# A two-layer transformer block on one core: squares of a head's norm on ScalarE, and the second output projection begun in halves of its rows

## The diff under test

In the attention, ScalarE squares each block's output, scaled as in its copy, straight from PSUM and accumulates the sum in the instruction; VectorE no longer squares and reduces a head's output. In the second layer, the splits of feature blocks 4 to 7 stand four places apart instead of three and those of 0, 1 and 2 follow the last place of the sticks. The first columns of the output projection take the weight rows in the order 2, 3, 0, 1 (pooling first) and are computed in two parts per row block: part 0 (pooling rows, 12 matmuls) of row block 0 ahead of the weighing and turn of place 97, those of 1 to 4 behind the sticks, then part 1 and the rest in turns.

```diff
--- before.py
+++ after.py
@@ -349,7 +349,9 @@
         plan += [("T", "w_in_2", j, 1024 + 512 * n) for n in range(2) for j in range(4)]
         for h in range(4):
             plan += [("F", "w_in_2", 512 + 128 * h), ("F", "w_in_2", 128 * h)]
-        plan += [("T", "w_out_2", j, 512 * n) for n in range(2) for j in range(4)]
+
+        OUT2_ROWS = ((2, 3, 0, 1), (0, 1, 2, 3))
+        plan += [("T", "w_out_2", j, 512 * n) for n in range(2) for j in OUT2_ROWS[n]]
         plan += ffn_plan(2)
         unit = {key: m for m, key in enumerate(plan)}
         raw_units = [m for m, key in enumerate(plan) if key[0] != "S"]
@@ -525,7 +527,8 @@
             if used:
                 mm.also(("used", m))
 
-        def pe_gemm_t(G, key, units, a_h, a_l, tb, used, wide=512, part=None):
+        def pe_gemm_t(G, key, units, a_h, a_l, tb, used, wide=512, part=None, rows=None):
+
 
             if part != 1:
                 G.open(key)
@@ -540,7 +543,7 @@
                 if isinstance(a_h, list):
                     xa, xb_ = [side[k][:, tb // 4, 128 * (tb % 4):128 * (tb % 4) + 128] for side in (a_h, a_l)]
                 else:
-                    o = 1024 * k + 128 * tb
+                    o = 1024 * (k if rows is None else per * rows[k // per] + k % per) + 128 * tb
                     xa, xb_ = a_h[:, o:o + 128], a_l[:, o:o + 128]
                 pe.i.matmul(bank[:, 0:wide], xa, h[:, c:c + wide], start=k == 0, stop=False)
                 pe.i.matmul(bank[:, 0:wide], xa, l[:, c:c + wide], start=False, stop=False)
@@ -1397,8 +1400,11 @@
             for k in range(4):
                 act.wait_ge(*stage_out[k].after(("v", CV0 + 4 + k)))
             act.wait_ge(*osb_out[g % 2].after(("b", g - 2)))
-            act.i.activation(osb[g % 2][:, 128 * i:128 * i + 128], uses.held[tile][:, 0:128], ACT.Copy,
-                             scale=small((t, "rc"), 2)[:, 0:1]).then_inc(*av.frees(uses, tile))
+            bank, rc = uses.held[tile], small((t, "rc"), 2)[:, 0:1]
+            act.i.activation(osb[g % 2][:, 128 * i:128 * i + 128], bank[:, 0:128], ACT.Copy, scale=rc).then_inc(*av.up())
+            act.wait_ge(*av.now())
+            act.i.activation(junk_a[:, 0:128], bank[:, 0:128], ACT.Square, scale=rc,
+                             accum_out=small(("subln", g), 24)[:, i:i + 1]).then_inc(*av.frees(uses, tile))
 
         def dve_outputs(t):
             kind, g, i = events[t]
@@ -1412,14 +1418,10 @@
                                 rc.unsqueeze(2).broadcast_to([128, 2, 64]), ALU.mult).then_inc(*dv.frees(uses, tile))
 
 
+
         def dve_subln(h):
-            ss, ob = small(("subln", h), 24), osb[h % 2]
+            ss = small(("subln", h), 24)
             dve.wait_ge(*av.after((place_of["b", h, 7], "out")))
-            dve.wait_ge(*dv.now())
-            dve.i.tensor_tensor(tcum[:, :], ob[:, :], ob[:, :], ALU.mult).then_inc(*dv.up())
-            dve.wait_ge(*dv.now())
-            dve.i.tensor_reduce(ss[:, 0:8], tcum.rearrange("p (n c) -> p n c", n=8), AX.X, ALU.add).then_inc(*dv.up())
-            dve.wait_ge(*dv.now())
             dve.i.tensor_scalar(ss[:, 0:8], ss[:, 0:8], 1.0 / 128, LN_EPS, ALU.mult, ALU.add).then_inc(*dv.up(("subln_var", h)))
 
         def act_subln(h):
@@ -1554,7 +1556,7 @@
         out_units = {}
         for w in ("w_out", "w_out_2"):
             for n in range(2):
-                out_units[w, n] = [unit["T", w, j, 512 * n] for j in range(4)]
+                out_units[w, n] = [unit["T", w, j, 512 * n] for j in (OUT2_ROWS[n] if w == "w_out_2" else range(4))]
 
         def pe_mix(first, last=None):
             for tb in range(first, first + 1 if last is None else last):
@@ -2526,7 +2528,8 @@
                     act.i.activation(yh[:, o:o + 512], uses.held[tile][:, :], ACT.Copy).then_inc(*av.up(tile))
 
 
-        split_at = {3 * PER_PAIR + 2 + 3 * n: k for n, k in enumerate((4, 5, 6, 7, 0, 1, 2))}
+
+        split_at = {3 * PER_PAIR + 2 + 4 * n: k for n, k in enumerate((4, 5, 6, 7))}
 
         def act_split(k):
             src = res[:, 1024 * k:1024 * k + 1024]
@@ -2544,6 +2547,8 @@
                 if what == "qk":
                     pe_project2(t, n, half)
                 else:
+                    if t == N_PIECE + 1:
+                        pe_out2_part(0, 0)
                     pe_stick(t)
 
         def act_sticks():
@@ -2555,6 +2560,8 @@
                     act_last_outputs(t)
                     if t in split_at:
                         act_split(split_at[t])
+            for k in range(3):
+                act_split(k)
 
         def dve_sticks():
             for what, t, n, half in stick_order():
@@ -2570,6 +2577,8 @@
                 else:
                     if t in split_at:
                         pool_split(split_at[t])
+            for k in range(3):
+                pool_split(k)
 
         def sp_sticks():
             for h in range(4):
@@ -2596,14 +2605,29 @@
             pe.wait_ge(*dv.after(("mod3", tb)))
             pe_turn(X["r"], "x3", tb, xb[tb % 4])
 
+
+
+        def pe_out2_part(part, tb):
+            pe.wait_ge(*po.after(("split", 2 if part else 7)))
+            if part:
+                pe.wait_ge(*dv.after(("sticko", 3, 0)))
+            pe_gemm_t(G["r"], ("out2", 0, tb), out_units["w_out_2", 0], yh, yl, tb, used=tb == 7, part=part, rows=OUT2_ROWS[0])
+
+        def out2_parts():
+            yield from ((0, tb) for tb in range(1, 5))
+            yield 1, 0
+            for tb in range(5, 8):
+                yield 1, tb - 4
+                yield 0, tb
+            yield from ((1, tb) for tb in range(4, 8))
+
         def pe_out2():
-            pe.wait_ge(*po.after(("split", 2)))
-            pe.wait_ge(*dv.after(("sticko", 3, 0)))
-            for n in range(2):
-                for tb in range(8):
-                    pe_gemm_t(G["r"], ("out2", n, tb), out_units["w_out_2", n], yh, yl, tb, used=tb == 7)
-                    if n and tb >= 4:
-                        pe_norm3(tb - 4)
+            for part, tb in out2_parts():
+                pe_out2_part(part, tb)
+            for tb in range(8):
+                pe_gemm_t(G["r"], ("out2", 1, tb), out_units["w_out_2", 1], yh, yl, tb, used=tb == 7)
+                if tb >= 4:
+                    pe_norm3(tb - 4)
 
 
 
@@ -2779,7 +2803,7 @@
             pe_pooling()
             G["r"], X["r"], Z["r"], O["r"] = ring(banks[0]), ring(*banks[1:3]), ring(*banks[3:6]), ring(*banks[6:8])
             pe_sticks()
-            G["r"], X["r"] = ring(*banks[0:5]), ring(*banks[5:8])
+            G["r"], X["r"] = ring(*banks[1:5], banks[0]), ring(*banks[5:8])
             pe_out2()
             pe_ffn(2, {("gate", 0): [lambda: pe_norm3(4)], ("up", 0): [lambda: pe_norm3(5)], ("gate", 1): [lambda: pe_norm3(6)],
                        ("up", 1): [lambda: pe_norm3(7)]}, nothing)
```

## The computation

```python
# first layer, diff_attention: 4 heads, 8 blocks of 128 queries, output width 128 per head
p = jax.nn.softmax(logits, axis=-1)
attn = p[:, :, 0] - lam * p[:, :, 1]
o = einsum('bhts,bshe->bthe', attn, v)
o = rms_norm(o, subln_g) * (1.0 - lam_init)      # mean of squares over the 128 of a head
...
# second layer
attn = stick_breaking_attention(q, k, v)          # 8 heads of 64, 512 columns
pool = pooling_mixer(u, w_pool, pool_scale)       # 512 columns
mix = jnp.concatenate([attn, pool], axis=-1) @ w_out
x = x + gate_m * rmsnorm(mix, g_mix_post)
h = rmsnorm(x, g_ffn_pre) * (1.0 + scale_f) + shift_f
```

## Where the time went without the edit

| | |
|---|---|
| time, median of 3 | 2539.69 us (2534.55 to 2541.43) |
| the profiled execution | 2536.39 us, span 2534.4 us |
| TensorE busy | 2403.1 us (95%) |
| VectorE busy | 1491.6 us (59%) |
| ScalarE busy | 944.3 us (37%) |
| GpSimd busy | 688.5 us (27%) |
| 1720 to 1730 us (sticks), of 10 us | TensorE 7.42, VectorE 9.48, ScalarE 7.42, GpSimd 3.03 |
| 385 to 570 us (attention and its end), of 185 us | TensorE 162.37, VectorE 133.06, ScalarE 125.14 |
| 490 to 500 / 500 to 510 / 510 to 520 us, ScalarE of 10 us | 8.76 / 8.43 / 7.93 |
| ScalarE's accumulator read (L1330, attention), x84 | 190 ns each |

### Profiler output for the unedited kernel

One profiled execution on the slowest core, in us unless ns is written; L12 is line 12 of the kernel. 1 busy time (PEld: TensorE's weight loads), 2 busy tenths in 40 slices (PEclk: granted clock), 3 DMA queues, 4 the chain that ended last, 5 costly groups with the idle time before them and its releaser, 6 DMA issues.

```text
span 2534.4 us, 31471 instructions
## 1 busy us (share of the span) xinstructions
PE 2403.1 (95%) x12119; PEld 1944.2 (77%) x12119; DVE 1491.6 (59%) x2500; ACT 944.3 (37%) x1762; POOL 688.5 (27%) x389
## 2 busy tenths in 40 slices
PE   8999968889999999999999989888989999999998
PEld 6678857777887777778887866666868888888887
DVE  3588998762766777753239037775476555544225
ACT  3467836661223232222113225553433233332112
POOL 3022210001135445542223211012224444442220
PEclk9999978999999999999999999998989999999999
DMA  5026441224215455454222210001332222233233
GB/s 173 9 64 195 161 156 56 96 66 147 103 56 154 154 158 158 146 202 166 91 100 75 75 42 18 26 18 67 100 94 73 84 75 92 84 133 117 100 108 116
DMA packets 216860, 260.00 MB, mean 103 GB/s; under 512 B 16364, under 2 KB 145916, under 8 KB 216712
## 3 DMA queue, kind: packets, MB, share of 16 engines
q1 hardware_dynamic: 216712, 258.00, 31.0%
HBM read 198.14 MB, written 59.82 MB: 102 GB/s over the span
## 4 chain that ended last, share of the span: by engine, by line
PE 55%; DVE 8%; DMA 2%; ACT 1%; issue 1%; POOL 1%; POOLq 0%; SPq 0%; DVEq 0%; ACTq 0%
PE bank L545 8%; PE bank L546 8%; PE bank L547 8%; PE bank L1878 7%; PE bank L1879 7%; PE bank L1880 7%; DVE rest L2498 3%; PE bank L521 2%; PE bank L523 2%; PE bank L522 2%; DMA early<-in_w_cond 1%; DVE took L2503 1%; DVE macc L1675 1%; POOL wl L502 1%; PE bank L2426 1%
## 5 line engine op out<-in xcount | busy, mean ns | idle before, releaser
L502 POOL TENSOR_TENSOR wl<-raw,wh 128x1024 fp32r<-128x1024 f32 x117 | 296.5, 2550 | 1338.8 <-ACT wh L485 1318.8
L545 PE MATMUL bank<-wh,yh 128*128 128x512 f32 x768 | 301.6, 393 | 3.7 <-POOL wl L502 1.7
L546 PE MATMUL bank<-wl,yh 128*128 128x512 f32 x768 | 299.5, 390 | 0.0
L547 PE MATMUL bank<-wh,yl 128*128 128x512 f32 x768 | 299.5, 390 | 0.0
L485 ACT ACTIVATE wh<-raw 128x1024 fp32r<-128x1024 f32 x117 | 123.2, 1057 | 311.0 <-PE bank L547 292.1
L497 POOL TENSOR_TENSOR wl<-res,wh 128x512 fp32r<-128x512 f32 x144 | 198.4, 1400 | 147.0 <-ACT wh L482 126.7
L1878 PE MATMUL bank<-yh,wh 128*128 128x512 f32 x576 | 225.2, 391 | 0.0
L1880 PE MATMUL bank<-yh,wl 128*128 128x512 f32 x576 | 224.1, 389 | 0.0
L1879 PE MATMUL bank<-yl,wh 128*128 128x512 f32 x576 | 224.1, 389 | 0.0
L497 POOL TENSOR_TENSOR wl<-raw,wh 128x512 fp32r<-128x512 f32 x108 | 156.3, 1461 | 232.1 <-ACT wh L482 232.1
L2077 DVE TENSOR_TENSOR res<-bank,res 128x512 f32<-128x512 f32 x96 | 65.6, 690 | 192.2 <-PE bank L547 192.2
(11 more groups left out here) (343 smaller groups left out, 5395.9 us busy)
## 6 DMA issues: line engine op xcount, KB each, us to landing
early<-in_w_cond SPq DMA_DIRECT2D x96, 256.0 KB, 3.0
raw<-in_w_gu SPq DMA_DIRECT2D x44, 512.0 KB, 4.2
raw<-in_w_down SPq DMA_DIRECT2D x44, 512.0 KB, 3.6
raw<-in_w_in SPq DMA_DIRECT2D x40, 512.0 KB, 4.1
qk_d<-res SPq DMA_DIRECT2D x36, 512.0 KB, 4.2
raw<-in_w_gate SPq DMA_DIRECT2D x22, 512.0 KB, 4.1
raw<-in_w_up SPq DMA_DIRECT2D x22, 512.0 KB, 4.3
res<-in_x SPq DMA_DIRECT2D x16, 512.0 KB, 10.0
```

The lines of the kernel that those rows point to most:

```text
L502: pool.i.tensor_tensor(wl[n % NU][:, :], raw_of(u)[:, :], wh[n % NU][:, :].bitcast(F32), ALU.subtract).then_inc(*po.up(("wl", u)))
L545: pe.i.matmul(bank[:, 0:wide], xa, h[:, c:c + wide], start=k == 0, stop=False)
L546: pe.i.matmul(bank[:, 0:wide], xa, l[:, c:c + wide], start=False, stop=False)
L547: last = pe.i.matmul(bank[:, 0:wide], xb_, h[:, c:c + wide], start=False, stop=k == nk - 1)
```

## On the chip

The edit hardly moved the run time (-0.36%).

The changed kernel took 2527.02 us (median of 6, 2521.8 to 2531.45), the kernel before 2535.85 us in the same session (median of 6). The ratio is 0.9964, 95% interval 0.9949 to 0.9979: 9.1 us faster, between 5.3 and 12.9 us by that interval (the two medians lie 8.8 us apart). The profiled execution took 2526.95 us against 2536.39 us.

A forecast was written before the change was run, and what follows sets the result against it. The prediction took VectorE as the bound in the sticks, with TensorE and ScalarE close behind. The second layer's net -5.5 us and an attention cancelling within 4 us gave 2534 us, range 2527 to 2542.

The forecast's parts named there:

- Hold-ups of VectorE: In the sticks' loop, three splits leave, so VectorE gains about 6 us, of which 4.2 us arrive before the last logits.
- Start of the remaining projection: At the end of the sticks, it starts about 1742.4 instead of 1746.65 us, 2.7 us of work done: 7 us gained.
- Late weights: At the output projection's second columns, weights split by ScalarE arrive later relative to their use: about 1.5 us given back.
- The sum of the second layer: Sticks and output projection together, after earlier projection start and later weights: net -5.5 us.
- The attention: VectorE loses 9.8 us of squares, ScalarE gets 17 us and has about 46 us idle: cancels within 4 us.
- way to the other side: In the attention, later PSUM bank release stalls TensorE 0.5 us in most of 32 events; with late weight split, about 2549 us.
- most likely within 0.3%: Verdict on the whole kernel's time: chance 0.48 within 0.3%, against 0.39 faster and 0.13 slower.

## Afterwards

### Why the prediction had most of the mechanism and too small a gain

**The main cause.** The gain that the runs show comes from the second layer, and from two things that need each other. From the first logits of the sticks to the last matmul the kernel takes 1013.7 to 1014.8 us with the change (five traces of the changed second layer) and 1019.9 to 1022.5 us without it (four traces): 6.5 us less between the two first traces, 6.7 us between the means. Three GpSimd subtractions left the loop in which VectorE is the bound. The first to the last logits took 229.4 to 229.7 us in those five traces, and 233.6 or 233.7 us in four of the five traces with all seven splits in the loop (236.7 us in the fifth). The output projection has work that needs none of the three, so TensorE went on at once. With the splits moved and the projection left whole the kernel was 5.3 us slower (ratio 1.0021, 1.001 to 1.0031); TensorE waited 8.66 us for GpSimd in its trace. With the halves alone and the splits in the loop it was 2.0 us faster (0.9992, 0.9981 to 1.0003). With both, and the squares left on VectorE, it was 4.3 us faster (0.9983, 0.9971 to 0.9994) and 6.9 us faster (0.9973, 0.9964 to 0.9983) in two batches. The four splits that stay in the loop also moved from every third to every fourth place; no run separates that from the three that left.

**Hold-ups of VectorE, 4.2 us expected ahead of the last logits:** right. The sticks' logits took 4.1 us less. In the loop seven hold-ups became four; a scan beside a subtraction still took 3.28 us and alone 1.22 us. In the Trainium skill, "SBUF — State Buffer", section "SBUF: two separate sides", the port pair that VectorE and GpSimd share is an exclusive lock for a whole instruction, taken by a VectorE operation with two SBUF inputs against a GpSimd operation that reads SBUF. By that rule, as an estimate from the trace's durations, a scan started 0.36 us after a subtraction of 2.65 us should take 2.29 + 1.22 = 3.5 us. The trace of the kernel before had 3.38 us, and agrees within 0.13 us.

**Start of the remaining projection, 7 us earlier with half a block done:** right. The prediction had it at 1742.4 us instead of 1746.65 us with 2.7 us done; it started at 1739.04 us in a trace that was 2.8 us ahead when the sticks began, which is 1741.8 us. The half took 2.8 us (1733.85 to 1736.69 us). No wait for the moved splits arose.

**Late weights, 1.5 us given back:** right. TensorE waited 0.20 + 0.71 + 0.71 = 1.6 us for split weights at the second columns, against 0.33 us before.

**The sum of the second layer, 5.5 us gained:** right for the stretch it was made for, 5.7 us up to the norms, and 1.0 to 1.2 us too small for the whole part, 6.5 us between the two first traces and 6.7 us between the means. It left out the norms: their transposes took 57.9 instead of 58.6 us. That goes with the clock. At a granted clock of 0.91 they took 57.8 to 58.0 us (five traces, all of kernels with the projection in halves), at 0.88 58.2 to 58.8 us (the other six, one of them of the changed kernel).

**The attention, set to nothing because VectorE's relief and ScalarE's new work cancel, within 4 us:** the times bear out the cancelling, but not the reason given, ScalarE's idle time. That reason also read the profile too low: ScalarE was idle for 185 - 125.14 = 59.9 us there, and 46 us is only what stood before its exponentials. Without any squares the kernel was 7.1 us faster (0.9972, 0.9957 to 0.9987) and the attention 8.5 us shorter, or 6.9 us against a trace with the same granted clock. So VectorE's squares cost time. With the squares on ScalarE the time was unchanged, 1.0001 (0.9989 to 1.0012) and 0.9997 (0.9985 to 1.0008), and the attention 2.4 us shorter in the trace: ScalarE's work costs time too.

What takes the gain back is shown only in part. The prediction's way to the other side was that an output's PSUM bank comes free later and stalls TensorE by 0.5 us in most of 32 events, to 2549 us. The bank does come free 0.56 us later, and TensorE's wait for it, 3.2 us in the kernel before and 5.0 us without any squares, is 8.6 us with the squares alone on ScalarE and 9.4 us in the changed kernel. But its idle time in the attention as a whole is 44.1 us with the squares on ScalarE, 44.4 us without any and 46.3 us before. The 6.1 us between the first two is busy time for the same matmuls, 185.7 against 179.3 us, at a granted clock of 0.87 against 0.89. Whether the later banks bring that clock about is not shown.

Attention lengths average 230.7 us over five traces with squares on ScalarE and 233.4 us over five with them on VectorE, but the two sets overlap (229.6 to 231.6 and 230.6 to 236.3 us), and the two longest, 235.6 and 236.3 us, had the lowest clocks, 0.85 and 0.84. Whether the squares are worth up to about 2.7 us or nothing stays open.

**Where it failed: the size of the gain, and with it the verdict "most likely within 0.3%".** The measured ratio was 0.9964, 9.1 us (5.3 to 12.9), where the sum had 5.5 us: 5.5 for the second layer and nothing for the attention. The step known to be too small is the second layer's term, which measured 6.5 to 6.7 us. The term set to nothing, the attention, may be up to 2.7 us, which would fill the rest, but the two comparisons of it alone measured nothing. 0.3% of this kernel is 7.6 us, so the part that is shown, 6.7 us, lies inside that bound and the measured 9.1 us outside it.

The single comparison also holds more than the change: of the 9.3 us between the two traces, 1.8 us lie in the first feed-forward, where the kernel before happened to fall to the lower clock for some matmuls. Three comparisons of the changed kernel gave 0.9964, 0.9958 and 0.9972. In the third the second layer alone, run beside it, gave 0.9973 and the squares alone 0.9997, so there the parts add up. The absolute time, predicted at 2534 us and measured at 2527.02 us, was also built on a median of 2539.69 us from three executions, and six put it at 2535.85 us. That the changed kernel gained 9 to 11 us in two comparisons and 7 us in one isn't explained by any stage of the traces; the comparisons differ in chip as well. It stays open.

### What to carry to other kernels

Moving work off a bound engine to the end of a stage pays only if the next stage can begin without it: here the same move cost 5.3 us alone, and once the projection began with the rows that were ready it was worth 3.7 us (from the first stick logits to the last matmul, 1017.8 us with the halves alone and 1014.1 us with both). Before moving work from one busy engine to another, time the kernel with that work gone from both: it was 7.1 us faster without any squares and no faster with them on ScalarE, so the move itself had nothing sure to give. Before calling a longer wait the cause of a longer stage, add up all the waits: TensorE's wait for one bank grew, and its idle time did not. For changes of 0.3%, compare the lengths of stages in several traces beside the times: the length of the changed stages repeated within 1 to 3 us where whole executions scattered by 10 us.

### What the runs showed of the hardware

At one place of the first feed-forward, with the same instructions in all kernels, TensorE waits for VectorE and then goes on with 512-column matmuls. In the kernel before it waited 2.46 us and went on at 0.63 us a matmul (the lower of its two clock levels, 1.2 GHz); in a trace of the changed kernel it waited 2.22 us and went on at 0.39 us. The length of the wait does not tell the two apart: in the two traces with the squares alone on ScalarE it waited 3.05 and 3.10 us and went on at 0.39 to 0.40 us, and with the halves alone it waited 2.57 us and went on at 0.63 us. The window 845 to 855 us ran at 0.83 of the clock in the kernel before and in two of three traces of the changed kernel, and at full clock in the third. The Trainium skill, "TensorE: Matmul & The Clock Gate", section "What's actually happening", calls the cost of the ramp run-variable. These traces agree.

The stretch from the first output projection to the first `sum2h` product took 545.6, 548.2 and 553.1 us in the three traces of the changed kernel. That is not the clock alone: from the first output projection to the sticks they took 925.7, 928.3 and 933.5 us, and of the 7.8 us between the first and the last 3.8 us are busy time of the same matmuls and 4.0 us waits.
